# Loading the rows of x once, writing low parts over raw weights, and dealing out places and loads of the weights anew

## The chip, the cores and the metric

The kernel runs on the 8 cores of one Trainium2 chip, each core with its own copy of the same program and its own inputs. The metric is the device time of the slowest core in microseconds (us). Each core computes the outputs of 64 of the 512 positions and sees, padded with zeros in front, the positions up to its own.

## The reference

One layer of a streaming encoder on x of shape (1, 512, 1024), in float32:

```python
hn = rms_norm(x, norm_mix)
gq, gk, gv, glr, og, aq, ak, av = split(hn @ w_in)      # 3088 columns
h = x + concat([gla_group(gq, gk, gv, glr, ..., og),    # linear attention, 4 heads
                band_attention(aq, ak, av, rel_bias)]) @ w_out   # 8 heads
h = h + peer_ffn(rms_norm(h, norm_ffn), peer_wq, peer_subkeys, peer_u, peer_v)
gate = sigmoid(rms_norm(h, norm_ple) @ w_ple_gate)
out = rms_norm(h + (p @ w_ple) * gate, final_norm)
```

peer_ffn picks, for each position and each of 8 heads, 16 of 16,384 experts, reads the two rows of 1024 numbers of each (u and v), and adds gelu(u . x) times a gate times v.

## The kernel before

**Weights.** All weight matrices but the small ones are cut into 28 units of 1024 x 256 (1 MiB each): 0 to 5 are keys and queries of both attentions, 6 and 7 the GLA values (`U_GV`), 8 and 9 the output gate, 10 and 11 the attention values (`U_AV`), 12 to 15 `w_out`, 16 to 23 `peer_wq` (a pair for each of four rounds), 24 to 27 `w_ple_gate` (27 is `LAST`). Units 0, 2 and 4 come with x in the first loads. Each other unit is loaded whole into a raw place (L356). For units in `SPLITS` ScalarE writes a high part (`high`, L845, or `high_gate`), VectorE the low part, raw minus high (`low`, L1077), and TensorE multiplies by both. Units 6, 7 and 18 to 23 are used raw.

**Places.** `RAWS` says which raw place holds which units in turn, `PAIRED` and `split_at` where high and low parts go; before, a low part has a place of its own. A unit may be loaded when the one before it in its place is done with: for most of them SP waits for `low_done`, as the raw data are no longer needed once the low part is made.

**The order of loads** is written out by hand in the SP program (L358 to L427): one in-order queue, each load behind the waits written before it. The rows of x are loaded at the start as `XR` (L363), squared in place on ScalarE for their norm (L882), and their room goes to units 11 and 6. They are loaded a second time as `XA` (L395) once the attention scores are done, and TensorE's `mix_x` (L628) multiplies them with the GLA scores.

**Stages.** TensorE runs: projections of x (L555), values, queries (to L528), GLA scores (L599), attention scores (L611 to L613), rest of the values and the gate units 8 and 9, `mix_x` and `mixed_values` in turn (L628, L639), transposes (L657), attention output (L669), `w_out` (L527, L528), the first query units 16 and 17, key scores (L715), the queries of round 1 (L736: unit 18, then 19), with the embedding product between (L725). Then come 64 experts per position (`PAIRS`): GpSimd (POOL) gathers for expert j one row of `uv` per partition, 1 MiB in all, into `row[j % 6]` (L487), VectorE multiplies (L1404), ScalarE takes the gelu (L1022), VectorE makes a diagonal matrix (L1409), TensorE adds (L784). Gather j waits until expert j - 6 has been added. After the last comes the gate stage and the output.

**Order on POOL** ahead of the gathers: gather 0 needs the first expert number, gathers 1 to 5 further numbers; gather 3 also waits for `s_h0_used`, gather 4 for the product of unit 18 (`q_t, 1, 0`), because unit 18 lies in its row (`UNIT_ROW`). Gather 5 waits for nothing more.

Of the kernel before, what the change touches and what calls it, by code (L numbers as in the profile page):

```python
# [29 lines left out]
CHUNK = 64  # L30
# [50 lines left out]
RING, DIAGS, H_ROW, UNIT_ROW = 6, 4, 3, 4  # L81
# [71 lines left out]
def build(nc, ins, out):  # L153
# [17 lines left out]
    def own(name, shape, dt=F32):  # L171
# [42 lines left out]
    VA = at("att_values", [P, NT, ATT_W], w_at)  # L214
    XR = [at(f"x_rows{t}", [P, D], w_at + 8 * KB * (10 + t // 2) + t % 2 * 4 * KB) for t in range(NT)]
    XA = [at(f"x_rows_again{t}", [P, D], (a + 40 * KB, b)[t // 2] + t % 2 * 4 * KB) for t in range(NT)]
    split_at = {n: [w_at + 8 * KB * j for j in pair] for n, pair in PAIRED.items()} | {
        U_AV: (a + 40 * KB, a + 32 * KB), 14: (b + 8 * KB, c + 8 * KB), 16: (a + 8 * KB, a + 16 * KB), 17: (a + 24 * KB, a)}
    wh = {n: at(f"w_high{n}", [P, ND, UC], where[0], F32R) for n, where in split_at.items()}
    wl = {n: at(f"w_low{n}", [P, ND, UC], where[1], F32R) for n, where in split_at.items()}  # L220
# [6 lines left out]
    mixed_at = cursor[0]  # L227
    raw_at = {"row": a + 8 * KB * UNIT_ROW, "keys": b, "mixed0": mixed_at, "mixed1": mixed_at + 8 * KB}
    raw = {n: at(f"w_raw{n}", [P, ND, UC], raw_at[place] if place in raw_at else w_at + 8 * KB * place) for n, place in PLACE.items()}
    mixed_end = mixed_at + 16 * KB  # L230
    GZ, W2 = at("glr_split", [P, SEQ], cursor[0], F32R), at("gate_w2_split", [P, QK_W], cursor[0] + 2 * KB, F32R)
    M2 = own("mixed_split", [P, ND, 2 * CHUNK], F32R)
# [14 lines left out]
    assert cursor[0] >= mixed_end  # L247
# [49 lines left out]
    s_xa = [sem(f"x_loaded_again{t}") for t in range(NT)]  # L297
# [1257 lines left out]
```

## Time and profile before

| | |
|---|---|
| median of 3 runs | 370.73 us (369.82 to 370.75) |
| the profiled execution | 368.84 us |
| its span (core 7, the slowest) | 367.1 us |
| spans of the 8 cores | 361.6 to 367.1 us |
| busy in the span | PE 299.4 us (82%), VectorE 245.1 (67%), ScalarE 125.4 (34%), POOL 100.1 (27%) |
| bytes moved by DMA | 106.60 MB, mean 290 GB/s |
| loads of raw units | 25, 9.8 us from issue to landing (median) |
| gathers | 62 whole ones, 13.2 us from issue to landing (median) |

The profile is that of core 7 unless another core is named. Times run from the first instruction of the core. PE is TensorE's matmul engine; a granted clock of 1.00 is full speed. Queue q1 holds the loads that SP issues, queue q0 the gathers that POOL issues; both use the same 16 DMA engines.

### The profile page before, as it was taken

What the parts mean: (1) busy time and instruction counts of PE and PEld (TensorE: products, weight loads), DVE (VectorE), ACT (ScalarE), POOL (GpSimd) and SP (SyncE); (2) the same over time, 40 slices, a digit from 0 to 9 for tenths busy, and PEclk for the clock granted to TensorE, in tenths of its full rate; (3) what the DMA queues carried; (4) which work ended last, traced back from release to release, by engine and by line L of the source; (5) the groups of instructions that cost most, each with busy time, mean ns of one, the idle gap of its engine ahead of it and who ended that gap; (6) DMA issues with size and microseconds to landing.
All of it is one profiled execution on the core that took longest, in us unless ns stands there. A gap on an engine that the chain in (4) does not pass through costs nothing.

```text
span 367.1 us, 4368 instructions; the slowest of 8 cores (361.6 to 367.1 us)
## 1 busy us (share of the span) xinstructions
PE 299.4 (82%) x1472; PEld 204.6 (56%) x1472; DVE 245.1 (67%) x684; ACT 125.4 (34%) x244; POOL 100.1 (27%) x104
## 2 busy tenths in 40 slices
PE   4999999997999999977669995677965686566794
PEld 3888899977899898822223662224722222122384
DVE  1762399899555739556886559865868867887515
ACT  3675278636634434200130010422002224330163
POOL 3220009400000003443333243243333353325004
PEclk9899999999899999999898999999999999999998
DMA  7999848729983989999999999999999999999500
GB/s 184 309 350 319 254 185 322 275 91 312 325 294 129 329 260 342 334 347 339 344 340 345 347 326 334 333 325 343 344 337 345 341 345 328 324 325 338 224 2 29
DMA packets 17973, 106.60 MB, mean 290 GB/s; under 512 B 2464, under 2 KB 3616, under 8 KB 6688
## 3 DMA queue, kind: packets, MB, share of 16 engines
q0 software_dynamic: 9504, 67.11, 53.7%
q1 hardware_dynamic: 8448, 39.21, 32.4%
q8 instruction: 12, 0.20, 0.2%
q14 instruction: 9, 0.07, 0.1%
HBM read 106.06 MB, written 0.26 MB: 290 GB/s over the span
## 4 chain that ended last, share of the span: by engine, by line
PE 46%; DMA 27%; DVE 17%; ACT 6%; issue 3%; POOL 1%; SPq 0%; DVEq 0%; POOLq 0%; ACTq 0%
DMA expert_row<-uv,expert 21%; PE bank L555 9%; PE bank L784 8%; DVE expert_row L1404 6%; PE bank L628 4%; PE bank L736 4%; DMA x_rows_again<-x 3%; PE bank L527 2%; DMA expert_row<-uv,last_expert_parts 2%; DVE diag L1409 2%; PE bank L528 2%; PE bank L639 2%; DVE hit L1382 2%; PE bank L538 2%; DMA gains_t<-gains_t 2%
## 5 line engine op out<-in xcount | busy, mean ns | idle before, releaser
L784 PE MATMUL bank<-expert_row,diag 128*128 128x512 f32 x256 | 125.7, 621 | 53.9 <-DVE diag L1409 53.2
L784 PEld LDWEIGHTS bank<-expert_row,diag 128*128 128x128 f32 x256 | 45.0, 193 | 125.9 <-issue 124.3
L487 POOL DMA_INDIRECT expert_row<-uv,expert x62 | 69.7, 1124 | 129.1 <-PE bank L784 111.9
L1404 DVE SCALAR_TENSOR_TENSOR expert_row<-expert_row,xf 128x1024 f32<-128x1024 f32 x64 | 78.2, 1222 | 31.1 <-DMA expert_row<-uv,expert 30.7
L1022 ACT ACTIVATE gelu<-acts 128x1 f32<-128x1 f32 x64 | 13.1, 204 | 151.4 <-DVE expert_row L1404 151.3
L1409 DVE TENSOR_SCALAR diag<-dup,gelu,gate 128x128 f32<-128x128 f32 x64 | 27.2, 424 | 24.7 <-ACT gelu L1022 24.0
L1077 DVE TENSOR_TENSOR w_low<-w_raw,w_high 128x2048 fp32r<-128x2048 f32 x13 | 30.1, 2315 | 4.3 <-ACT w_high L845 4.3
L845 ACT ACTIVATE w_high<-w_raw 128x2048 fp32r<-128x2048 f32 x13 | 24.6, 1910 | 2.2 <-PE bank L628 2.2
L736 PEld LDWEIGHTS bank<-h_gained_t,w_raw 128*128 128x128 f32 x192 | 22.9, 192 | 3.8 <-issue 3.8
L736 PE MATMUL bank<-h_gained_t,w_raw 128*128 128x64 f32 x192 | 22.6, 272 | 0.0
L527 PE MATMUL bank<-w_high,own_split 128*128 128x256 f32 x88 | 22.2, 289 | 0.3 <-DVE w_low L1077 0.2
L528 PE MATMUL bank<-w_low,own_split 128*128 128x256 f32 x88 | 21.5, 281 | 0.0
L628 PE MATMUL bank<-gla_scores_t,x_rows_again 128*128 128x256 f32 x64 | 17.0, 416 | 1.9 <-DMA x_rows_again<-x 1.9
L515 PE MATMUL bank<-w_high,xg_t_high 128*128 128x256 f32 x64 | 18.3, 287 | 0.0
L516 PE MATMUL bank<-w_low,xg_t_high 128*128 128x256 f32 x64 | 18.1, 283 | 0.0
L517 PE MATMUL bank<-w_high,xg_t_low 128*128 128x256 f32 x64 | 18.1, 283 | 0.0
L527 PEld LDWEIGHTS bank<-w_high,own_split 128*128 128x128 f32 x88 | 16.6, 188 | 1.1 <-DVE w_low L1077 0.7
L471 POOL COPY x_own_t<-x_own_t_in 128x512 f32<-128x512 f32 x1 | 0.6, 608 | 60.5 <-PE bank L528 60.5
L465 POOL TENSOR_SCALAR bias<-valid,bias_far 128x320 f32<-128x320 f32 x4 | 8.3, 2085 | 31.7 <-DMA bias<-bias_near 31.7
L528 PEld LDWEIGHTS bank<-w_low,own_split 128*128 128x128 f32 x88 | 16.6, 189 | 0.0
L555 PE MATMUL bank<-xg_t_high,first_high 128*128 128x512 f32 x48 | 13.1, 410 | 3.2 <-ACT first_high L877 3.2
L1100 DVE TENSOR_TENSOR first_low<-x_t_first_weights,first_high 128x768 fp32r<-128x768 f32 x8 | 7.7, 956 | 11.4 <-ACT first_high L877 11.4
(225 smaller groups left out, 482.2 us busy)
## 6 DMA issues: line engine op xcount, KB each, us to landing
w_raw<-weights SPq DMA_DIRECT2D x25, 1024.0 KB, 9.8
x_t_first_weights<-first SPq DMA_DIRECT2D x8, 640.0 KB, 12.3
x_rows<-x SPq DMA_DIRECT2D x4, 512.0 KB, 19.5
x_rows_again<-x SPq DMA_DIRECT2D x4, 512.0 KB, 7.7
w_ple<-w_ple SPq DMA_DIRECT2D x2, 512.0 KB, 7.5
keys_t<-keys_t SPq DMA_DIRECT2D x1, 1024.0 KB, 12.7
expert_row<-uv,expert POOLq DMA_INDIRECT x62, 13.2
bias<-bias_near SPq DMA_DIRECT2D x1, 384.0 KB, 5.0
```

The costliest lines, as they stand in the source:

```text
L487: nc.gpsimd.indirect_dma_start(row[j % RING][:], None, ins["uv"], bass.IndirectOffsetOnAxis(ap=expert[:, j:j + 1], axis=0)).then_inc(s_row ...
L515: mm(o, XH[:, d, tok[t]], wh[s][:, d, :], start=(d == 0), stop=False)
L527: mm(o, split[:, d, :], wh[n][:, d, :], start=(opens and d == which[0]), stop=False)
L528: last = mm(o, split[:, d, :], wl[n][:, d, :], start=False, stop=(ends and d == which[-1]))
L555: last = mm(ps.at(name)[:], (FH if u_high else FL)[:, u, d, col], x[:, d, :], start=(d == 0 and made is s_hi0), stop=(d == ND - 1 and made ...
L628: last = mm(ps.at(("ax", d))[:, 0:UC], XA[t][:, d * P:(d + 1) * P], AT[:, :, t * CHUNK:(t + 1) * CHUNK], start=(t == 0), stop=(t == NT - 1))
L736: last = mm(ps.at(name)[:, side * CHUNK:(side + 1) * CHUNK], raw[n][:, d, side * DK:(side + 1) * DK], HT[:, d, :], start=(d == 0), stop=(d ...
L784: last = mm(acc[half][:], diag[j % DIAGS][:], row[j % RING][:, D + half * SEQ:D + (half + 1) * SEQ], start=False, stop=(j == PAIRS - 1))
L845: A(wh[n][:], raw[n][:], ACT.Copy).then_inc(s_hi, 1)
L1077: V_.tensor_tensor(wl[n][:], raw[n][:], wh[n][:].bitcast(F32), ALU.subtract).then_inc(s_lo, 1)
L1404: V_.scalar_tensor_tensor(out=u, in0=u, scalar=1.0, in1=XF[:], op0=ALU.mult, op1=ALU.mult, accum_out=acts[:, j:j + 1]).then_inc(s_dot, 1)
L1409: V_.tensor_scalar(diag[j % DIAGS][:], dup[:], gel[:, j:j + 1], gate[:, j:j + 1], ALU.mult, ALU.mult)\
```

## The change

- `XR` is no longer overwritten: the squares go to a tile of their own (`squares`), each after the one before it; `mix_x` reads `XR`; the second load and its tiles `XA` are gone. Places 10 and 11, where `XR` lies, hold nothing else until unit 22 and 23.
- A low part is written over its raw unit (`wl` has the address of `raw`), and the high part goes to the place that `HIGH_AT` names. So a place comes free when the products with the unit are done, and the SP waits name banks that are full (`ps.is_full`).
- Places are dealt out anew: units 16, 17, 18, 13 and 19 lie in rows of the expert ring (`row1`, `row3`, `row4`, `row5`), 24 in `keys`.
- The order and the waits of the loads are new, from unit 11 on. Gather 5 now waits for the product of unit 19 (`q_t, 1, 1`), as gather 4 does for that of unit 18.
- `low` loses two waits of its own (units 14 and 17); ScalarE's order of work stays, with other waits in `freed`.

```diff
-RAWS = {0: (U_AV, LAST), 1: (1, 8, 14, 20), 2: (3, 9, 15, 21), 3: (5, 13, 17, 23), 10: (U_AV + 1, 12, 16, 22), 11: (U_GV, 19),
-        "row": (U_GV + 1, 18), "keys": (26,), "mixed0": (24,), "mixed1": (25,)}
+RAWS = {0: (U_AV, 9), 1: (1, U_GV, 26), 2: (3, U_GV + 1, LAST), 3: (5, 12, 25), 4: (14,), 7: (U_AV + 1, 20), 8: (21,), 9: (8, 15),
+        10: (22,), 11: (23,), "row1": (16,), "row3": (17,), "row4": (18,), "row5": (13, 19), "keys": (24,)}
-PAIRED = {1: (4, 7), 3: (5, 8), 5: (6, 9), U_AV + 1: (4, 7), 8: (5, 8), 9: (6, 9), 12: (4, 7), 13: (5, 8), 15: (6, 9),
-          24: (4, 7), 25: (5, 8), 26: (6, 9), LAST: (1, 2)}
+HIGH_AT = {1: 4, 3: 5, 5: 6, U_AV + 1: 8, 8: 4, 9: 5, 12: 6, 13: 0, 15: 5, 24: 6, 25: 0, 26: 9, LAST: 5}
...
+    wl = {n: at(f"w_low{n}", [P, ND, UC], place_at[PLACE[n]], F32R) for n in wh}
...
             sp.dma_start(p_t[:].rearrange("p k t -> p (k t)"), ins["p_t"]).then_inc(s_pt_in, 16)
-            sp.wait_ge(s_ssq, NT)
+            sp.wait_ge(*ps.is_full("ak1"))
             unit(U_AV + 1)
-            unit(U_GV)
+            unit(8)
             sp.wait_ge(*ps.is_full("glr"))
             sp.wait_ge(s_xo, ND)
             sp.dma_start(BIAS[:, :, FAR:SEQ], ins["bias_near"]).then_inc(s_bias, 16)
-            sp.wait_ge(*low_done(1))
-            unit(8)
-            sp.wait_ge(*low_done(3))
+            sp.wait_ge(*ps.is_full("gq"))
+            unit(U_GV)
+            sp.wait_ge(*ps.is_full("aq0"))
+            unit(U_GV + 1)
+            sp.wait_ge(*ps.is_full(("av", 0, NT - 1)))
             unit(9)
-            sp.wait_ge(*low_done(5))
-            unit(13)
-            sp.wait_ge(*low_done(U_AV + 1))
+            sp.wait_ge(*ps.is_full("aq1"))
             unit(12)
-            sp.wait_ge(*ps.is_full(("av", 0, NT - 1)))
-            unit(U_GV + 1)
             sp.wait_ge(s_chain_d, 6)
...
             sp.wait_ge(*ps.is_full(("score", HP - 1)))
-            for t in range(NT):
-                sp.dma_start(XA[t][:], ins["x"][t * P:(t + 1) * P, :]).then_inc(s_xa[t], 16)
-            sp.wait_ge(*low_done(8))
-            unit(14)
-            sp.wait_ge(*low_done(9))
-            unit(15)
+            unit(13)
             for h in range(HP):
                 sp.wait_ge(*ps.was_read(("score", h)))
...
-            sp.wait_ge(*low_done(12))
-            unit(16)
-            sp.wait_ge(*low_done(13))
-            unit(17)
-            sp.wait_ge(*low_done(15))
-            unit(21)
+            sp.wait_ge(*ps.is_full("og0"))
+            for n in (15, 14, 16, 17, 20, 21):
+                unit(n)
+            sp.wait_ge(*ps.is_full(("ax", ND - 1)))
+            unit(22)
+            unit(23)
             sp.wait_ge(*ps.is_full("gla_o"))
+            unit(26)
+            unit(LAST)
+            sp.wait_ge(*ps.is_full("pv1"))
             unit(18)
+            unit(24)
+            sp.wait_ge(*ps.is_full("wo0"))
+            unit(25)
+            sp.wait_ge(*ps.is_full("wo1"))
             unit(19)
-            sp.wait_ge(*low_done(14))
-            unit(20)
-            sp.wait_ge(*low_done(16))
-            unit(22)
-            sp.wait_ge(*low_done(17))
-            unit(23)
-            sp.wait_ge(*ps.is_full("pv1"))
-            unit(LAST)
-            unit(26)
-            sp.wait_ge(*ps.is_full("wo3"))
-            sp.wait_ge(s_x2l, 4)
-            unit(24)
-            sp.wait_ge(s_xi_moved, 1)
-            sp.wait_ge(*ps.is_full(("q_t", 0, 1)))
-            unit(25)
...
-                if j == UNIT_ROW:
-                    pool.wait_ge(*ps.is_full(("q_t", 1, 0)))
+                if j in (4, 5):
+                    pool.wait_ge(*ps.is_full(("q_t", 1, j - 4)))
...
-                        pe.wait_ge(s_xa[t], 16)
+                        pe.wait_ge(s_x[t], 16)
...
-                A(XR[t][:], XR[t][:], ACT.Square, accum_out=ssq[:, t:t + 1]).then_inc(s_ssq, 1)
+                if t:
+                    act.wait_ge(s_ssq, t)
+                A(squares[:], XR[t][:], ACT.Square, accum_out=ssq[:, t:t + 1]).then_inc(s_ssq, 1)
```

## Rows read from the trace of the kernel before

**Rows 1.** Spans and mean granted TensorE clocks of two of the cores

```profile
core 0: 366.2 us, clock 0.959
...
core 7: 367.1 us, clock 0.977
```

**Rows 2.** Core 7 by stretches: length, PE, PEld, VectorE, ScalarE, POOL, clock, DMA share, GB/s

```profile
88.00:98.00 10.00, 8.07 (x38) 6.87 (x37) 6.03 (x13) 6.88 (x10) 0.00 (x0) 0.83 0.99 305
...
110.00:116.00 6.00, 6.00 (x50) 5.79 (x50) 1.64 (x3) 2.80 (x3) 0.00 (x0) 1.00 0.04 16
...
118.00:128.00 10.00, 9.48 (x79) 9.08 (x78) 7.66 (x10) 4.53 (x9) 0.00 (x0) 1.00 1.00 348
...
130.00:140.00 10.00, 9.96 (x92) 9.07 (x91) 4.24 (x25) 2.43 (x8) 0.00 (x0) 1.00 0.92 302
140.00:146.00 6.00, 6.00 (x49) 5.28 (x47) 5.69 (x44) 3.93 (x6) 3.10 (x3) 1.00 1.01 351
146.00:346.00 200.00, 146.06 (x475) 68.28 (x475) 142.80 (x479) 38.56 (x117) 71.81 (x63) 0.98 0.99 336
```

**Rows 3.** POOL's timeline: gathers 0, 5 and 6 of core 7, gather 0 of core 0

```profile
140.18 1.22 POOL L487 DMA_INDIRECT expert_row<-uv,expert  x1 [11.05 <-DVE expert L1342]
...
151.07 1.93 POOL L487 DMA_INDIRECT expert_row<-uv,expert  x1 [0.27 <-issue]
157.52 1.73 POOL L487 DMA_INDIRECT expert_row<-uv,expert  x1 [4.52 <-PE bank L784]
...
139.66 1.22 POOL L487 DMA_INDIRECT expert_row<-uv,expert  x1 [11.03 <-DVE expert L1342]
```

**Rows 4.** DMA queues of core 7 (packets, MB, share), from 140 to 145, then from 145 to 147

```profile
q1 hardware_dynamic: 246, 1.76, 99.7%
...
q0 software_dynamic: 37, 0.30, 55.7%
```

**Rows 5.** SP's timeline of core 7: start, length, what was issued, how many

```profile
87.57 0.33 SPq L402 DMA_DIRECT2D keys_t<-keys_t  x1
...
115.09 0.80 SPq L356 DMA_DIRECT2D w_raw<-weights  x2
...
128.44 1.27 SPq L356 DMA_DIRECT2D w_raw<-weights  x3
```

**Rows 6.** TensorE's timeline of core 7, where `mix_x` begins

```profile
90.95 2.34 PE L628 MATMUL bank<-gla_scores_t,x_rows_again 128*128 128x256 f32 x5 [1.93 <-DMA x_rows_again<-x]
```

**Rows 7.** Core 7 by stretches, around that wait

```profile
89.00:91.00 2.00, 0.07 (x2) 0.08 (x1) 1.90 (x6) 2.00 (x4) 0.00 (x0) 1.00 1.00 293
91.00:92.00 1.00, 1.00 (x3) 0.83 (x4) 0.48 (x1) 0.98 (x3) 0.00 (x0) 0.55 0.92 336
```

**Rows 8.** Lines L611 and L657, first to last start: core 7, core 1, core 0

```profile
L611 PE MATMUL bank<-att_k_high,att_q_high x4: 396/398/475, 76.4 to 78.6; 128*128 128x512 f32 x4
...
L657 PE MATMUL bank<-ident,att_scores x16: 272/273/280, 113.6 to 116.1; 128*128 128x128 f32 x16
...
L611 PE MATMUL bank<-att_k_high,att_q_high x4: 396/398/475, 73.2 to 75.4; 128*128 128x512 f32 x4
...
L657 PE MATMUL bank<-ident,att_scores x16: 272/273/280, 107.5 to 110.0; 128*128 128x128 f32 x16
...
L611 PE MATMUL bank<-att_k_high,att_q_high x4: 392/392/470, 78.2 to 80.4; 128*128 128x512 f32 x4
...
L657 PE MATMUL bank<-ident,att_scores x16: 272/273/280, 113.1 to 115.6; 128*128 128x128 f32 x16
```

**Rows 9.** Core 0: queue q0 from 140 to 292.5, and the stretch behind it

```profile
q0 software_dynamic: 6798, 49.53, 95.2%
...
292.50:295.50 3.00, 0.94 (x3) 0.11 (x1) 2.50 (x14) 0.20 (x1) 2.54 (x2) 1.00 0.97 317
```

**Rows 10.** ScalarE's timeline of core 7 between the products of `mix_x`

```profile
104.60 1.90 ACT L845 ACTIVATE w_high<-w_raw 128x2048 fp32r<-128x2048 f32 x1
109.46 0.48 ACT L943 ACTIVATE gla_mixed_x_t<-bank,gains_t 128x256 f32<-128x256 f32 x1 [2.96 <-PE bank L628]
```

More of the change, by code:

```diff
@@ L68 @@
 SPLITS = (U_AV, 1, 3, 5, U_AV + 1, 8, 9, 12, 13, 15, 16, 14, 17, *range(U_GATE, N_UNITS))
-RAWS = {0: (U_AV, LAST), 1: (1, 8, 14, 20), 2: (3, 9, 15, 21), 3: (5, 13, 17, 23), 10: (U_AV + 1, 12, 16, 22), 11: (U_GV, 19),
-        "row": (U_GV + 1, 18), "keys": (26,), "mixed0": (24,), "mixed1": (25,)}
+RAWS = {0: (U_AV, 9), 1: (1, U_GV, 26), 2: (3, U_GV + 1, LAST), 3: (5, 12, 25), 4: (14,), 7: (U_AV + 1, 20), 8: (21,), 9: (8, 15),
+        10: (22,), 11: (23,), "row1": (16,), "row3": (17,), "row4": (18,), "row5": (13, 19), "keys": (24,)}
 PLACE = {n: place for place, units in RAWS.items() for n in units}
-PAIRED = {1: (4, 7), 3: (5, 8), 5: (6, 9), U_AV + 1: (4, 7), 8: (5, 8), 9: (6, 9), 12: (4, 7), 13: (5, 8), 15: (6, 9),
-          24: (4, 7), 25: (5, 8), 26: (6, 9), LAST: (1, 2)}
+HIGH_AT = {1: 4, 3: 5, 5: 6, U_AV + 1: 8, 8: 4, 9: 5, 12: 6, 13: 0, 15: 5, 24: 6, 25: 0, 26: 9, LAST: 5}
 G_MIX, G_FFN, G_PLE, G_FINAL = 0, ND, 2 * ND, 3 * ND
 FOUND = TOPK // 2
-RING, DIAGS, H_ROW, UNIT_ROW = 6, 4, 3, 4
+RING, DIAGS, H_ROW = 6, 4, 3
 PARTED = 2
@@ L213, in build @@
               for i, part in enumerate(("high", "low"))]
-    VA = at("att_values", [P, NT, ATT_W], w_at)
+    VA = at("att_values", [P, NT, ATT_W], a + 32 * KB)
     XR = [at(f"x_rows{t}", [P, D], w_at + 8 * KB * (10 + t // 2) + t % 2 * 4 * KB) for t in range(NT)]
[L216 to L220, printed above, removed]
+    place_at = {"keys": b} | {f"row{j}": a + 8 * KB * j for j in range(RING)} | {j: w_at + 8 * KB * j for j in range(SLOTS)}
+    raw = {n: at(f"w_raw{n}", [P, ND, UC], place_at[place]) for n, place in PLACE.items()}
+    wh = {n: at(f"w_high{n}", [P, ND, UC], place_at[place], F32R) for n, place in HIGH_AT.items()} | {
+        n: at(f"w_high{n}", [P, ND, UC], where, F32R) for n, where in
+        ((U_AV, a + 40 * KB), (14, b + 8 * KB), (16, a + 16 * KB), (17, a))}
+    wl = {n: at(f"w_low{n}", [P, ND, UC], place_at[PLACE[n]], F32R) for n in wh}
     ident, dup, ones = own("ident", [P, P]), own("dup", [P, P]), own("ones", [P, SEQ])
@@ L225, in build @@
     X2 = own("own_split", [P, ND, 2 * CHUNK], F32R)
[L227 to L230, printed above, removed]
     GZ, W2 = at("glr_split", [P, SEQ], cursor[0], F32R), at("gate_w2_split", [P, QK_W], cursor[0] + 2 * KB, F32R)
+    squares = at("squares", [P, D], cursor[0])
     M2 = own("mixed_split", [P, ND, 2 * CHUNK], F32R)
@@ L246, in build @@
     RM, w2 = own("gla_rms", [P, QK_W]), own("gate_w2", [P, QK_W])
-    assert cursor[0] >= mixed_end
     HT = own("h_gained_t", [P, ND, CHUNK])
@@ L296, in build @@
     s_raw = {place: sem(f"raw_loaded_{place}") for place in RAWS}
-    s_xa = [sem(f"x_loaded_again{t}") for t in range(NT)]
     s_hi, s_gate_hi, s_lo = sem("weights_high"), sem("gate_weights_high"), sem("weights_low")
@@ L624, in mix_x @@
                     for t in range(NT):
-                        pe.wait_ge(s_xa[t], 16)
+                        pe.wait_ge(s_x[t], 16)
                 pe.wait_ge(*ps.is_free(("ax", d)))
                 for t in range(NT):
-                    last = mm(ps.at(("ax", d))[:, 0:UC], XA[t][:, d * P:(d + 1) * P], AT[:, :, t * CHUNK:(t + 1) * CHUNK],
+                    last = mm(ps.at(("ax", d))[:, 0:UC], XR[t][:, d * P:(d + 1) * P], AT[:, :, t * CHUNK:(t + 1) * CHUNK],
                               start=(t == 0), stop=(t == NT - 1))
@@ L834, in _ @@
             A = nc.scalar.activation
-            freed = {1: ["ak1"], 3: ["ak1"], 5: ["ak1"], U_AV: [], U_AV + 1: ["gq"], 8: ["aq0"], 9: ["aq1"], 12: [("av", 1, NT - 1)],
-                     13: ["og0"], 15: ["og1"], 14: [("ax", ND - 1)], 16: [("av", 1, NT - 1)], 17: [("av", 1, NT - 1)],
-                     24: ["wo0"], 25: ["wo1"], 26: ["wo3"], LAST: [("q_t", 2, 0), ("q_t", 2, 1)]}
+            freed = {1: "ak1", 3: "ak1", 5: "ak1", U_AV + 1: "ak1", 8: "gq", 9: "aq0", 12: "aq1", 13: "og1", 15: "og1",
+                     14: ("ax", ND - 1), 16: ("av", 1, NT - 1), 17: "gla_o", 24: "wo0", 25: "wo1", 26: "wo3", LAST: "wo3"}
             def high(n):
                 act.wait_ge(*raw_ready(n))
-                for name in freed[n]:
-                    act.wait_ge(*ps.is_full(name))
+                if n in freed:
+                    act.wait_ge(*ps.is_full(freed[n]))
                 A(wh[n][:], raw[n][:], ACT.Copy).then_inc(s_hi, 1)
@@ L850, in high_gate @@
                     act.wait_ge(*raw_ready(n))
-                    for name in freed[n]:
-                        act.wait_ge(*ps.is_full(name))
+                    act.wait_ge(*ps.is_full(freed[n]))
                 for d in range(half * ND // 2, (half + 1) * ND // 2):
@@ L1072, in low @@
                 dve.wait_ge(*high_done(n))
-                if n == 14:
-                    dve.wait_ge(*ps.is_full(("p_t", HP - 1)))
-                elif n == 17:
-                    dve.wait_ge(*ps.is_full("gla_o"))
                 V_.tensor_tensor(wl[n][:], raw[n][:], wh[n][:].bitcast(F32), ALU.subtract).then_inc(s_lo, 1)
```

## The prediction

> **What bounds the kernel now.** I read the spans of the cores first. The time is that of the slowest core, so a gain on core 7 alone ends at core 0, 0.9 us below it [rows 1]; each step is therefore worked out for both. Then the busy times by stretches. From 146 to 346 the DMA engines are 0.99 busy at 336 GB/s, while VectorE works 142.80 us of the 200 and TensorE 146.06 [rows 2]. 64 gathers of 1 MiB are 67.1 MB, and 67.1 MB at 336 GB/s are 199.7 us: the expert stage lasts as long as its bytes take, 3.12 us for each gather. It can end sooner only if its bytes begin to flow sooner. So the question is what holds the first gather back.
>
> POOL's timeline and the DMA queues answer it. Core 7 issues gather 0 at 140.18, core 0 at 139.66 [rows 3]. But from 140 to 145 the queue of the SP loads has 99.7% of the engines' time to itself, and only between 145 and 147 do the gathers take over, with 0.30 MB there [rows 4]. I put the effective start of the gathers at 146.0, on core 0 about the same: nearly 6 us after they were asked for, behind weights that were still to come. Those weights are late for a reason. The engines stand at a share of 0.04 from 110 to 116 [rows 2]; SP issues the next two units at 115.09 and three more only at 128.44 [rows 5]. Nine units, 9.44 MB, are loaded after 116.
>
> The second holdup is on TensorE. On core 7 `mix_x` waits 1.93 us for the second load of x [rows 6]: TensorE is busy 0.07 of 2 us, and then the granted clock is 0.55 of full speed, close to the lower of its two levels (1.2 of 2.4 GHz) [rows 7].
>
> **The change part by part.** *The second load of x goes.* TensorE finds its rows there. What that is worth is read from the way between the attention scores (L611) and the transposes (L657), which holds this wait, the slow clock behind it and whatever waits come up in their stead. It is 113.6 - 76.4 = 37.2 us on core 7, 113.1 - 78.2 = 34.9 on core 0, and 107.5 - 73.2 = 34.3 on core 1, which shows no wait for x [rows 8]. So core 7 gains 2.9 us and core 0 0.6, in all that follows up to the issue of gather 0: 140.18 - 2.9 = 137.3 and 139.66 - 0.6 = 139.1.
>
> *The loads are dealt out anew.* After the keys (issued at 87.57 [rows 5]) the new program has keys and x_own (1.25 MiB) and units 15, 14, 16, 17, 20, 21, 22, 23, 26, 27, 18, 24, 25, 19: 15.25 MiB or 15.99 MB. SP issues six units at once when `og0` is full, which is before the keys are issued, so they stand behind them without a pause. The rest needs `ax7`, `gla_o`, `pv1`, `wo0`, `wo1`. `ax7` is full near 109, shortly before the transposes at 113.6 - 2.9 = 110.7 [rows 8]; the 7.6 MB ahead of it take the engines 23.5 us, to 112.1, so the pause of 110 to 116 is gone, and each later wait is over with at least one unit still queued. The loads then run through. Their rate is the mean over the stretches in which q1 alone was at work: (305 x 10 + 348 x 10 + 302 x 10 + 351 x 6) / 36 = 324 GB/s [rows 2]. Their start is 1 us after the issue, as the loads issued at 115.09 have done almost nothing by 116. So q1 is empty at 88.6 + 15.99 / 0.324 = 88.6 + 49.4 = 138.0 on core 7, and 1.8 us later, 139.8, on core 0, which is that much behind at L611 [rows 8]. Bounds: 302 GB/s gives 52.9 us and 141.5, 351 gives 45.6 and 134.2.
>
> *What a gather needs before its bytes flow.* The trace of before never shows it bare. From below it is the 1 us of an SP load. From above it is 2.4 us: on core 0, at 292.50, 48 gathers (50.33 MB) had been issued and 49.53 MB had arrived, so the engines had 0.80 MB left, 2.4 us at 336 GB/s, when the next gather was issued, and still were 0.97 busy [rows 9]. I take 2.4, as POOL's own instruction already takes 1.22 of it [rows 3]. The gathers then start at the later of two times: on core 7 max(138.0, 137.3 + 2.4) = 139.7, on core 0 max(139.8, 139.1 + 2.4) = 141.5.
>
> *The sum.* Core 7: 146.0 - 139.7 = 6.3 us, 367.1 - 6.3 = 360.8. Core 0: 146.0 - 141.5 = 4.5 us, 366.2 - 4.5 = 361.7. Core 0 is now the slowest, and the span falls by 367.1 - 361.7 = 5.4 us. The profiled execution of 368.84 becomes 363.4; it lies 1.9 under the median of 370.73, so the median becomes 365.3.
>
> *Edits that I cost at nothing.* Unit 16 arrives after 1.25 + 3 MiB, 4.46 MB at 305 GB/s: 88.6 + 14.6 = 103.2. ScalarE would split it at 104.60 - 2.9 = 101.7, so it waits 1.5 us; behind it in ScalarE's order stands the copy of 109.46, due at 106.6, and the split takes 1.90, so it must begin by 104.7 [rows 10]. That slack of 1.5 us is the cover; past it each us of lateness falls on `mixed_values` and so on TensorE, and the same time again if its clock drops. Unit 15 has about the same slack. The squares in a tile of their own wait for each other by a semaphore; the norm is read long before TensorE gets through the first projections. Low parts written in place are the same instructions on the same sizes; I bound them at nothing from both sides, since VectorE reads and writes as much. Unit 11 is asked for later, but split only after `gq`. Gather 5, issued at 151.07 before, must now wait until unit 19's product, which ends before gather 6's 157.52 by at least one expert's adding, near 155.3, on the shifted scale near 152.4 [rows 3]. With five gathers in front the engines are supplied until 139.7 + 15.6 = 155.3: 2.9 us later, against the 2.4 that a gather needs. If that cover is gone it costs what is missing, at most 1 us on core 0. Behind gather 5 on POOL stands gather 6, which waits for expert 0 anyway.
>
> A rule on the queues speaks against this sum. From 140 to 145, with three gathers issued, q1 kept 99.7% [rows 3, 4]. The Trainium skill (DMA: Bandwidth & Descriptors, Queues, rings and completion order) has each DMA engine take turns between the queues that it has work for; by that rule, the gathers were not ready before 145, and the sum is that of the first rival, 2.8 us where mine is 5.4.
>
> **The rivals.** *The 5 us are the gather's own.* If the engines do share, 145.2 - 140.18 = 5.0 us is the time that a first gather needs, and the weights in front cost little. Then core 7 starts at 137.3 + 5.0 = 142.3 and ends at 363.4, core 0 at 144.1 and 364.3: 2.8 us less, 367.9. For it: the start of the gathers was never seen without the weights. Against it: the 2.4 us of rows 9. Chance 0.06.
>
> *The ring gives it back.* The gathers start 6.3 us earlier, but TensorE and VectorE only 2.9 (core 0: 4.5 and 0.6), so 3.4 to 3.9 us of the ring's slack are used up, and rows 9 show a moment with none to spare. If the engines that use the rows become the bound for good, only TensorE's own gain is left: core 0 at 365.6, core 7 at 364.2, 1.5 us less, 369.2. Against it: VectorE is busy 142.80 of 200 us [rows 2], so it catches up between its bursts. Chance 0.10.
>
> *The change does not do what it says:* a wait of another kind, say for a place, keeps SP's pauses, and core 0, which gains only 0.6 by x, stays near 370.7. For it: the new waits name banks in mid-chain. Chance 0.06.
>
> *Slower.* The run of 15.99 MB now ends with unit 19, without which POOL does not issue gather 5. If q1 gets less than 15.99 / (146.0 - 88.6) = 279 GB/s, it ends later than before. At 250 it takes 64 us, to 152.6: 6.6 us lost, 377.3. Against it: the lowest rate of a busy stretch is 302 [rows 2], and 2.1 MB less are moved. With the late units of rows 10 in it, chance 0.06.
>
> **How the numbers follow.** The forecast has 0.72. Its own ends: a gather that needs 1 us makes core 0 start at 140.1 and end at 360.3, 363.9 in the median; q1 at 302 GB/s makes it start at 143.3, end at 363.5, and give 367.1. The spread of the runs before, 0.9 us, extends the low end to 363.0, and the first rival the high end to 368.4. That leaves out the last three, 0.22, of which the ring's half is partly inside. A measurement can tell 0.3%, 1.1 us: faster means under 369.6. That is the forecast, the first rival and six tenths of the ring's: 0.84; same 0.10, slower 0.06.
>
> **What would show it.** No load `x_rows_again`; `mix_x` (L628 before) follows the gate units at once, at full clock; L611 to L657 near 34.3 us on all cores; a DMA share of 0.9 or more from 90 to 138 with no pause at 110; SP's last unit issued near 125; gather 0 near 137.3 on core 7, with q0 at full rate by 140; 3.12 us per gather after that. It is wrong if q0 starts 5 us after gather 0 though q1 is empty, if the DMA share falls in the expert stage, or if ScalarE waits for raw units 15 to 17 long enough for TensorE to pause.

## Result and profile after the change

The changed kernel takes 365.18 us (median of 10 runs, 364.66 upwards), the kernel before 370.74 us beside it; the ratio is 0.9862, 95% interval 0.9838 to 0.9885. A second set of runs on the same terms gave 365.53 us and 0.9852 [0.9815, 0.9888]. The forecast was 365.3 us, a gain of 5.4. The profiled execution took 365.15 us, so here profile and median agree, whereas the profile of before lay 1.9 us under its median. In some executions of either kernel the cores of one half of the chip run at a lower granted clock and take longer; the medians count them, while the ratios and the core columns of the table below leave them out.

Spans and clocks of the same two cores as in [rows 1]:

```profile
core 0: 363.3 us, clock 0.970
...
core 7: 361.9 us, clock 0.975
```

Core 0 is the slowest, as forecast, but at 363.3 instead of 361.7, and only just: core 6 has 363.2, and in a second profile of the same kernel (below) it is core 7 with 363.3. The way between scores and transposes, which answers to [rows 8], on core 7 (first and last start stand behind the durations):

```profile
L592 PE MATMUL bank<-att_k_high,att_q_high x4: 392/392/471, 75.9 to 78.0; 128*128 128x512 f32 x4
...
L638 PE MATMUL bank<-ident,att_scores x16: 272/272/278, 110.1 to 112.6; 128*128 128x128 f32 x16
```

That is 110.1 - 75.9 = 34.2 us, where it was 37.2; core 0 has 34.2 too, and all eight cores lie between 34.1 and 34.3. `mix_x` (L609 now) starts with no wait and at full clock: 64 matmuls at a median of 379 ns.

SP's timeline of core 0, and core 0 by stretches with the columns of [rows 2]:

```profile
88.67 0.33 SPq L391 DMA_DIRECT2D keys_t<-keys_t  x1
...
89.52 35.94 SPq L352 DMA_DIRECT2D w_raw<-weights  x14
```

```profile
110.00:116.00 6.00, 6.00 (x56) 5.98 (x55) 3.90 (x7) 3.78 (x4) 0.00 (x0) 1.00 0.99 350
116.00:137.00 21.00, 20.29 (x178) 19.20 (x177) 12.44 (x32) 7.63 (x19) 0.61 (x1) 1.00 0.99 338
137.00:140.00 3.00, 3.00 (x17) 1.87 (x15) 2.93 (x29) 1.15 (x2) 1.22 (x1) 1.00 0.75 311
140.00:145.00 5.00, 5.00 (x44) 4.80 (x43) 4.65 (x30) 3.26 (x7) 1.87 (x2) 1.00 0.90 298
145.00:147.00 2.00, 2.00 (x11) 1.25 (x10) 1.83 (x18) 0.00 (x0) 0.24 (x1) 1.00 1.03 242
147.00:150.00 3.00, 3.00 (x29) 3.00 (x28) 1.15 (x2) 0.00 (x0) 1.65 (x2) 1.00 0.93 281
150.00:160.00 10.00, 9.29 (x46) 5.86 (x45) 5.57 (x11) 2.69 (x6) 4.23 (x4) 1.00 0.99 324
146.00:346.00 200.00, 152.20 (x479) 69.83 (x477) 141.48 (x465) 38.97 (x118) 69.12 (x63) 0.96 0.97 328
```

All 14 units go out in one run of 35.94 us, the last near 125. The pause of [rows 2] is gone: the DMA share from 110 to 116 is 0.99 on core 0 and 1.02 on core 7, where it was 0.01 and 0.04. The loads are done about 139.9 on core 0 and 136.6 on core 7 (forecast 139.8 and 138.0). Now the gathers: POOL's timeline of core 0, which answers to [rows 3], then its queues from 137 to 140 and from 140 to 145, which answer to [rows 4]:

```profile
138.28 1.22 POOL L468 DMA_INDIRECT expert_row<-uv,expert  x1 [11.02 <-DVE expert L1319]
...
146.76 0.94 POOL L468 DMA_INDIRECT expert_row<-uv,expert  x1 [3.53 <-PE bank L751]
148.00 0.95 POOL L468 DMA_INDIRECT expert_row<-uv,expert  x1 [0.30 <-issue]
153.85 0.94 POOL L468 DMA_INDIRECT expert_row<-uv,expert  x1 [4.90 <-PE bank L717]
155.62 0.94 POOL L468 DMA_INDIRECT expert_row<-uv,expert  x1 [0.84 <-PE bank L765]
```

```profile
q1 hardware_dynamic: 130, 0.92, 73.4%
...
q0 software_dynamic: 196, 1.47, 88.8%
```

In the packets of the trace, the first one of a gather starts at 140.63 on core 0 and at 138.62 on core 7: 2.35 and 1.95 us after gather 0's issue (lead, below). In the kernel before it was 5.11 and 4.99 us. But the first gathers are slow. From 145 to 147 they move 242 GB/s at a share of 1.03: the engines are busy, and each packet takes longer (a packet of 8 KB about 560 ns against 385 later). The 328 GB/s of the stretch 146 to 346 are not to be set against the 336 of [rows 2]: the last gather has landed at 342.3 here, so nearly 4 us of that stretch hold no gathers. Up to 342 the rate is 334, against 337 on core 7 of the kernel before.

Means over the eight cores of the profiled executions: gather 0 is issued at 137.1 before and 136.7 after, the lead is 5.1 and 2.3 us, and 63.9 MiB of gathers take 199.9 and 201.0 us from the first packet.

### The profile page after: what moved, and what is told of

The parts are those of the page before. It is cut to its first block, busy times and chain, and to the rows that moved or that the text cites. A ratio compares the mean times of both kernels' runs of the same rounds, so it can differ in the third digit from the quotient of the medians.

```text
span 363.3 us, 4363 instructions; the slowest of 8 cores (359.3 to 363.3 us)
## 1 busy us (share of the span) xinstructions
PE 303.0 (83%) x1472; PEld 205.4 (57%) x1472; DVE 244.3 (67%) x684; ACT 125.1 (34%) x244; POOL 99.0 (27%) x104
## 4 chain that ended last, share of the span: by engine, by line
PE 36%; DVE 27%; DMA 25%; ACT 7%; issue 4%; DVEq 0%; SPq 0%; ACTq 0%; POOLq 0%
DMA expert_row<-uv,expert 24%; PE bank L536 10%; DVE expert_row L1381 7%; PE bank L765 6%; PE bank L609 3%; DVE diag L1386 3%; PE bank L508 2%; DVE w_low L1054 2%; PE bank L717 2%; PE bank L509 2%; PE bank L620 2%; DVE hit L1359 2%; DMA gains_t<-gains_t 2%; DVE w_low L1060 2%; ACT gelu L1003 1%
## 5 line engine op out<-in xcount | busy, mean ns | idle before, releaser
L765 PE MATMUL bank<-expert_row,diag 128*128 128x512 f32 x256 | 130.1, 641 | 47.4 <-DVE diag L1386 47.1
L765 PEld LDWEIGHTS bank<-expert_row,diag 128*128 128x128 f32 x256 | 46.2, 197 | 122.5 <-issue 121.2
L468 POOL DMA_INDIRECT expert_row<-uv,expert x62 | 67.4, 1086 | 130.6 <-PE bank L765 108.7
L1386 DVE TENSOR_SCALAR diag<-dup,gelu,gate 128x128 f32<-128x128 f32 x64 | 26.4, 412 | 27.5 <-ACT gelu L1003 26.1
L1054 DVE TENSOR_TENSOR w_low<-w_raw,w_high 128x2048 fp32r<-128x2048 f32 x13 | 30.1, 2315 | 9.7 <-ACT w_high L825 9.7
L717 PEld LDWEIGHTS bank<-h_gained_t,w_raw 128*128 128x128 f32 x192 | 22.9, 192 | 3.8 <-issue 3.8
L717 PE MATMUL bank<-h_gained_t,w_raw 128*128 128x64 f32 x192 | 22.6, 272 | 0.0
L446 POOL TENSOR_SCALAR bias<-valid,bias_far 128x320 f32<-128x320 f32 x4 | 9.2, 2297 | 32.4 <-DMA bias<-bias_near 32.4
L609 PE MATMUL bank<-gla_scores_t,x_rows 128*128 128x256 f32 x64 | 15.3, 384 | 0.0
```

What stands on the lines that cost most here:

```text
L468: nc.gpsimd.indirect_dma_start(row[j % RING][:], None, ins["uv"], bass.IndirectOffsetOnAxis(ap=expert[:, j:j + 1], axis=0)).then_inc(s_row ...
L609: last = mm(ps.at(("ax", d))[:, 0:UC], XR[t][:, d * P:(d + 1) * P], AT[:, :, t * CHUNK:(t + 1) * CHUNK], start=(t == 0), stop=(t == NT - 1))
L717: last = mm(ps.at(name)[:, side * CHUNK:(side + 1) * CHUNK], raw[n][:, d, side * DK:(side + 1) * DK], HT[:, d, :], start=(d == 0), stop=(d ...
L765: last = mm(acc[half][:], diag[j % DIAGS][:], row[j % RING][:, D + half * SEQ:D + (half + 1) * SEQ], start=False, stop=(j == PAIRS - 1))
L1054: V_.tensor_tensor(wl[n][:], raw[n][:], wh[n][:].bitcast(F32), ALU.subtract).then_inc(s_lo, 1)
L1386: V_.tensor_scalar(diag[j % DIAGS][:], dup[:], gel[:, j:j + 1], gate[:, j:j + 1], ALU.mult, ALU.mult)\
```

## Experiments

Each kernel ran beside the kernel before on the same chip. The table holds, over the executions of a kernel, the mean span of the eight cores, the slowest core (median), and the mean difference inside a pair of cores (0 and 1, 2 and 3, 4 and 5, 6 and 7); "lead" is the mean over the cores of one profiled execution, from gather 0's issue to its first packet.

```
kernel                       time    mean core  slowest  pair diff.  lead
before (3 chips)      370.2-371.2  365.2-365.4  368.4-369.4  4.0-4.3  5.1
after                      365.18      361.5     363.3      2.5      2.3
after_again                365.53      361.9     363.7      2.2      2.3
e1 x loaded again          366.70      361.7     365.0      3.9      2.3
e2 loads held back         371.50      365.4     369.8      6.0      4.8
e3 both                    372.69      365.9     370.9      7.6      5.0
e4 ring free               365.41      361.3     363.6      3.4      2.3
e7 unit 16 earlier         365.74      361.7     363.9      2.7      2.4
e8 2.1 MB less (after)     366.15      362.0     364.1      2.8      2.3
e9 1.05 MB more            366.64      362.4     364.6      2.7      3.2
e10 w_ple behind x (bef.)  370.71      365.5     368.9      4.7      5.1
e11 half units (before)    371.49      364.8     369.6      6.9      4.4
e12 gate units late        366.51      362.2     364.7      2.7      2.4
e13 2 units less (before)  368.40      362.5     366.6      4.2      2.3
```

### The two parts undone one by one

**x loaded again.** The second load of x put back into the changed kernel, into the same tiles:

```
             sp.wait_ge(*ps.is_full(("score", HP - 1)))
+            sp.wait_ge(s_ssq, NT)
+            for t in range(NT):
+                sp.dma_start(XR[t][:], ins["x"][t * P:(t + 1) * P, :]).then_inc(s_xa[t], 16)
             unit(13)
...
-                        pe.wait_ge(s_x[t], 16)
+                        pe.wait_ge(s_xa[t], 16)
```

> The changed kernel, with x loaded a second time (into the same tiles) once the attention scores are done, and mix_x waiting for it. Theory of the bytes (the expert stage ends when its bytes allow): 2.1 MB more in front of the gathers move the end of the SP loads from about 139 to 145, the gathers start then and not near 140.6, and on the late cores TensorE waits 1 to 2 us for x again: 369.5 to 370.7. Rival (only TensorE's wait for x was worth something, the weights in front of the gathers cost nothing): 0.6 to 2.9 us more than the changed kernel, 366 to 368.

366.70 us, ratio 0.9884 [0.9857, 0.9911]: the rival's time, and nearly 3 us under the theory's. The 2.1 MB cost nothing that the mean core shows, for they go out before the keys, where the engines had idle time: the DMA share of core 0 from 80 to 90 is 0.81 here and 0.33 in the changed kernel. The mean core and the lead stay as after. What comes back is TensorE's wait, and it falls on one core of each pair: 2.9 us on core 0, 2.7 on core 2, 2.6 on core 4, 2.5 on core 7; cores 3, 5 and 6 have none, core 1 0.5. Core 0's TensorE timeline at the wait, and core 0 by stretches behind it:

```profile
92.82 1.62 PE L613 MATMUL bank<-gla_scores_t,x_rows 128*128 128x256 f32 x3 [2.89 <-DMA x_rows<-x]
```

```profile
90.00:92.00 2.00, 0.00 (x0) 0.00 (x0) 1.81 (x6) 2.00 (x3) 0.00 (x0) 0.95 1.03 305
92.00:94.00 2.00, 1.18 (x3) 1.03 (x4) 1.57 (x1) 1.95 (x3) 0.00 (x0) 0.50 0.88 303
94.00:96.00 2.00, 2.00 (x7) 1.55 (x6) 0.72 (x1) 0.00 (x0) 0.00 (x0) 0.50 1.06 340
96.00:98.00 2.00, 2.00 (x11) 1.91 (x9) 0.00 (x0) 0.00 (x0) 0.00 (x0) 0.50 0.98 284
98.00:100.00 2.00, 2.00 (x9) 1.75 (x9) 0.42 (x1) 1.33 (x3) 0.00 (x0) 0.84 1.04 359
```

TensorE does nothing from 90 to 92, then works for nearly 6 us at a clock of 0.50, its lower level. On cores 2, 4 and 7 the granted clock stays at 1.00 through the wait and behind it. The way from scores to transposes is 116.6 - 77.3 = 39.3 us there and 36.1 to 36.2 on the other three late cores, 34.2 to 34.3 on the other four. The spans follow: 366.3, 365.5, 363.8 and 365.0 on the late cores, 360.4, 361.3, 359.6 and 360.5 on their partners. So the wait for x is a matter of the slowest core: it is worth 1.2 to 1.5 us of the time and nothing in the mean. (These are six executions, from 364.94 to 368.09 us, and the intervals of the two ratios overlap, so the size is a rough one.)

**Loads held back.** Units 22, 23, 26 and 27 are asked for only when `pv1` is full, so that a pause comes back (on core 0 the DMA share is 0.03 from 116 to 120):

```
-            sp.wait_ge(*ps.is_full(("ax", ND - 1)))
+            sp.wait_ge(*ps.is_full("pv1"))
             unit(22)
```

> The changed kernel, x loaded once, but units 22, 23, 26, 27 are asked for only when pv1 is full, so that the pause of the queue after unit 21 is there again. Theory of the bytes: the SP loads end near 145, the gathers start there and not at 140.6, 4.4 us later; if the slow gathers 1 to 3 of the changed kernel run at full rate again because they queue up, some 2 us of that come back: 367.0 to 369.5. Rival (a first gather needs 5 us of its own, or the engines take turns between the queues): no change, 365.2.

371.50 us, ratio 1.0028 [1.0009, 1.0047]: above both ranges. The lead is back at 4.4 to 5.2 us on all cores, and the mean core is where it was before, 3.9 us above the changed kernel (365.4 against 361.5). The rest is a mishap of this edit: unit 19 lands so late that TensorE waits for it (L717), 4.0 us on core 6 and 3.8 on core 0, and the gathers run dry. Two things can be read from it. First, core 0's queues from 137 to 140 and from 142 to 145; gather 0 was issued at 137.61:

```profile
q1 hardware_dynamic: 144, 1.04, 101.1%
```

```profile
q0 software_dynamic: 56, 0.46, 50.4%
q1 hardware_dynamic: 80, 0.55, 47.4%
```

The gathers do not wait until q1 is empty. They start 4.73 us after the issue, with 1.46 MB of loads still to come, and then the two queues share the engines in halves. Second, the stretch 160 to 169 of cores 6 and 7, two cores of a pair:

```profile
160.00:169.00 9.00, 9.00 (x21) 4.22 (x21) 4.69 (x7) 0.74 (x4) 5.71 (x5) 0.84 0.75 242
160.00:169.00 9.00, 6.71 (x21) 2.46 (x20) 5.91 (x21) 0.94 (x5) 2.81 (x3) 1.00 1.00 401
```

Core 6, short of work, moves 242 GB/s, and core 7 takes 401; together 643, against two times 341 when both are at it. Cores 0 and 1 (251 and 404) and cores 4 and 5 (299 and 383) show the same: one core of a pair gets what the other leaves.

**Both undone together.**

> Both edits in one: x loaded a second time and waited for, and the pause of the loads back. Places, low parts over raw weights and gather 5's wait stay as changed. If the two holdups are all that the change removed, it takes what the kernel before takes: 370.0 to 371.5. Rival (something else in the change, the low parts in place or the places, gives part of the gain): under 369.

372.69 us, ratio 1.0063 [1.0041, 1.0086], above both: the late units of the second edit now hit the core that the wait for x has already put behind, and the pair difference is 7.6 us. That is over 2 us more than the kernel before, so this run doesn't show that the two holdups are all that the change removed. The two losses, 1.2 to 1.5 and over 6 us, add up to more than the change's gain, so e2 oversizes its part; e13 below has the cleaner size.

### What held the first gather back

**Two units less in the kernel before.** GpSimd sets units 26 and 27 to zero, and their loads are left out:

```
-            unit(LAST)
-            unit(26)
...
+            pool.wait_ge(*ps.is_full("pv1"))
+            for n in (LAST, 26):
+                nc.gpsimd.memset(raw[n][:], 0.0).then_inc(s_raw[PLACE[n]], 16)
```

> The kernel before without the loads of units 26 and 27, which GpSimd sets to zero instead: 2.1 MB, 6.2 us, less in front of the gathers, in loads of the usual size; the x reload and its wait stay. Theory (most of the five us from gather 0's issue to its first packet were the weights in front): the lead falls to 2.0 to 3.5 us and the time by 2.5 to 4.4 us, 366.8 to 368.7. Rival (the five us are the gather's own): lead 5.0, and at most the 1.4 us of shared bytes are won: 369.8 to 371.2.

368.40 us, ratio 0.9928 [0.9901, 0.9956]: the theory's time. The lead falls to 1.9 to 2.9 us. On core 7 gather 0 is issued at 142.29, q1 is down to 4.3% between 144 and 145, and from 145 to 148 the gathers are at work:

```profile
q0 software_dynamic: 91, 0.75, 78.0%
```

The mean core gains 2.8 us, from 365.3 to 362.5, as much as its lead loses (5.1 - 2.3 = 2.8). The agreement is not exact: the lead is known from single profiles only, and between those two the mean core falls by 2.0 us. The slowest core gains only 2.2 us (368.8 on that chip to 366.6) and the pair difference stays at 4.2, as the wait for x is still there (1.8 to 2.8 us on cores 1, 3, 5 and 7). So these are two separate things: the weights in front move all cores, the wait for x moves the later core of a pair.

**Half units in the kernel before**, four of them (22, 23, 26, 27), loaded by half and the rest set to zero:

```
+            sp.wait_ge(s_zero, 1)
-            unit(22)
+            unit(22, 2)
```

> The kernel before, in which only the first half of units 22, 23, 26 and 27 is loaded and the rest set to zero by GpSimd: 2.1 MB less in front of the gathers, the x reload and its wait stay. Theory (three of the five us from gather 0's issue to its first packet were the weights in front): the lead falls from 5.0 to 2.0 to 3.2 us, and the time by 3.0 to 4.4 us, to 366.3 to 367.7. Rival (the five us are the gather's own): lead 5.0, and at most the 0.48 MB that shared the engines with the gathers are won, 1.4 us: 369.3 to 370.7.

371.49 us, ratio 0.9999 [0.9971, 1.0027]. It did not do what it was made for. Half a unit has rows of 4 KB instead of 8 KB, and on core 7 from 134 to 137 the engines moved only 0.42 MB at a share of 73.8%, 139 GB/s; on the late cores q1 ended at 151 to 156. Those four cores had leads of 5.1 to 5.5 us with about 1 MB left in q1 at the first packet, the other four 3.1 to 3.9 us with 0.2 to 0.5 MB left. It says nothing on the time, but the lead goes with what q1 still holds. Here is gather 0 of the eight cores in all 14 profiled executions:

```
MB left in q1 when gather 0 is issued   gathers   lead in us: mean (lowest to highest)
under 0.7                                    54      2.3 (1.9 to 3.5)
0.7 to 1.1                                   10      2.6 (1.9 to 3.1)
1.1 to 1.6                                    7      2.9 (2.1 to 3.9)
1.6 to 1.8                                    9      4.3 (3.6 to 5.1)
1.8 to 2.5                                   24      5.1 (4.3 to 5.5)
2.9 to 3.2                                    8      4.8 (4.4 to 5.3)
```

A backlog costs up to 3 us of lead and then no more: from about 1.8 MB to the 3.2 MB seen here, the gather gets in after some 5 us. The backlog is not all: leads of 3.0 to 3.5 us stand in the first line too, two of them with q1 empty for over 3 us (e8 below). What makes these is open. The kernel before had 1.75 to 2.2 MB left, the changed one 0 to 0.6.

**More bytes in the changed kernel.** w_ple is loaded a second time behind unit 25:

```
+            for k in range(KE):
+                sp.dma_start(w_emb[k][:], ins["w_ple"][:, k * D:(k + 1) * D]).then_inc(s_emb, 16)
             sp.wait_ge(*ps.is_full("wo1"))
```

> w_ple is loaded a second time behind unit 25 of the changed kernel: 1.05 MB, 3.1 us, more in SP's queue. Theory (the stage ends when its bytes are moved): the engines stood idle only 0.7 to 2 us before the first gather's bytes, so 1.1 to 2.4 us are added, 366.3 to 367.6, and on the cores on which the queue still holds loads at gather 0's issue its first packet comes 4.5 to 5.2 us after the issue. Rival: the gathers' start is set by their issue alone and the 1.05 MB slip in between: 365.2 to 365.7.

366.64 us, 1.1 more than the changed kernel beside it (365.53): the low end of the theory. The intervals of the two ratios, 0.9868 [0.9827, 0.9909] and 0.9852, overlap; the mean core is 0.5 us later, the slowest 0.9. The leads are 2.1 to 4.3 us, shorter than expected, with 1.2 to 1.8 MB left at the issue. 3.1 us of bytes cost about one, since the rest fell into time in which the engines had nothing to do.

**Less bytes in the changed kernel.** Of units 18, 19, 24 and 25 only the first half is loaded (the same edit as above):

> Of units 18, 24, 25 and 19 of the changed kernel only the first half is loaded, the other half is set to zero by GpSimd: 2.1 MB, 6.2 us, less in SP's queue before the gathers. Theory: since the change the first gather is bound by its own issue, which TensorE's chain sets, and no longer by the weights in front; the queue is empty about 6 us before gather 0 and the time stays at 364.7 to 365.5. Rival: the last loads still hold it (they ended within 2 us of its issue on most cores, and on cores 3 and 5 it took 3 us instead of 2): then all cores show a lead of 1.9 to 2.0 us and the time is 363.6 to 364.4.

366.15 us, ratio 0.9870 [0.9828, 0.9912] against 0.9852: no gain. On core 0 q1 ends at 131.8 instead of 139.9, gather 0 is issued at 136.80 and its lead is 1.91. On cores 1 and 2 q1 ends at 133.9 and 134.0, and the leads are 3.07 and 3.22 all the same. Five idle us ahead of gather 0 buy nothing: since the change the start is bound by the issue of gather 0, which waits for VectorE's search for the first experts (the wait on L1319 in POOL's timeline above), and no longer by the loads.

**Gate units asked for late** in the changed kernel, when they were before:

```
-            unit(24)
-            sp.wait_ge(*ps.is_full("wo0"))
-            unit(25)
             sp.wait_ge(*ps.is_full("wo1"))
             unit(19)
+            sp.wait_ge(*ps.is_full("wo3"))
+            unit(24)
+            sp.wait_ge(*ps.is_full(("q_t", 0, 1)))
+            unit(25)
```

> The changed kernel in which units 24 and 25 are asked for when they were before, at wo3 and at q_t(0, 1), and last; units 18 and 19 keep their place ahead of them. The bytes are the same. Theory (engines' time): the queue runs dry near 133, so 24 and 25 lie mostly in idle time and end near 141 to 143: 365.8 to 367.0, with leads of 2 to 3.5 us. Rival (it is the late asking of these two that held the first gather back before): leads of 4.5 to 5.2 us and 367.5 to 369.5.

366.51 us, leads of 1.9 to 3.1 us: the theory. Asking late for the last two alone is not what held the gather back; what was still queued behind the earlier pauses is the reading that is left, and e13 bears it out.

**w_ple behind x** in the kernel before:

```
             sp.wait_ge(s_chain_d, 6)
-            for k in range(KE):
-                sp.dma_start(w_emb[k][:], ins["w_ple"][:, k * D:(k + 1) * D]).then_inc(s_emb, 16)
...
             sp.dma_start(XI_IN[:].rearrange("p d t -> p (d t)"), ins["x_own_t"]).then_inc(s_xi, 16)
+            for k in range(KE):
+                sp.dma_start(w_emb[k][:], ins["w_ple"][:, k * D:(k + 1) * D]).then_inc(s_emb, 16)
```

> The kernel before with w_ple (1.05 MB) loaded behind x_own instead of ahead of the second load of x: the same bytes, x 3 us earlier. Theory (the wait for x hits the later core of each pair and throws it back): no core waits for x, the way from scores to transposes is 34.3 to 34.9 us on all cores, the mean over the cores stays within 0.7 us, the slowest core gains 1 to 2 us, and the time is 369.2 to 370.2. Rival (the weights in front of the gathers are the bound, whatever TensorE does): 370.7 to 371.4.

370.71 us, ratio 1.0007 [0.9989, 1.0026]. The waits for x did not go: 2.3 us on core 0, 2.0 on core 2, 2.1 on core 4, 2.9 on core 7. x is asked for only when the scores are made and w_ple was not in its way, so this run tells nothing of either theory, except that again one core of each pair waits.

### What else might cost time in the changed kernel

**Ring free.** `h_mixed` and unit 19 get other places (unit 19 is now asked for when `wo2` is full), so that gathers 3 and 5 wait for nothing but their rows' numbers:

```
-4: (14,), ... "row5": (13, 19)
+4: (14, 19), ... "row5": (13,)
...
-                if j == H_ROW:
-                    pool.wait_ge(s_h0_used, 1)
-                    for g in range(2):
-                        pool.wait_ge(*ps.was_read(f"gain{g}"))
-                if j in (4, 5):
-                    pool.wait_ge(*ps.is_full(("q_t", 1, j - 4)))
+                if j == 4:
+                    pool.wait_ge(*ps.is_full(("q_t", 1, 0)))
```

> The changed kernel with the ring freed: h_mixed lies in the room of mixed_split and unit 19 in the place of unit 14 (asked for when wo2 is full), so gather 3 waits for no h_mixed and gather 5 for no product. In the changed kernel gathers 1 to 3 took 3.4 to 4.2 us each and not 3.1, with only 1.3 to 2 gathers outstanding. Theory of depth (the rate falls when too few gathers are queued): 2.5 or more outstanding, full rate from the first, 1.5 to 2 us less, 363.2 to 363.8. Rival (the packets are slow at that time for a reason outside the queue): no change, 365.2.

365.41 us, ratio 0.9868 [0.9839, 0.9897]: the rival. Gather 3 goes out at 142.98 on core 0 instead of 146.76 and gather 5 at 145.66 instead of 153.85, and it buys nothing. The late issue of these two is not what makes the first gathers slow: from 145 to 154 the eight cores move 2483 GB/s together, between the two profiles of the changed kernel (2320 and 2519, below).

**Unit 16 earlier.** The order of the six units is 15, 16, 17, 14, 20, 21:

> The changed kernel with unit 14 loaded behind 15, 16 and 17 instead of between 15 and 16, so that unit 16 lands 3 us earlier. In the changed kernel ScalarE waits 3.4 us for unit 16 and TensorE never pauses for it. Theory (the wait is slack): ScalarE's wait for unit 16 falls below 1 us and the time stays, 364.9 to 365.9. Rival (the wait is handed on): up to 1.5 us less, 363.7 to 364.5.

365.74 us, ratio 0.9863 [0.9843, 0.9882]: no change in time, as the theory has it. Its other half was missed: core 0's ScalarE still waits 5.0 us for raw units, 2.8 at most (after: 5.3 in all, 3.4 at most), core 7's 1.4. TensorE pauses for none of it in either.

**The changed kernel again.**

> The changed kernel unchanged, as the reference for the runs beside it: 365.2 (364.6 to 366.0). Its profile is of another execution: if the slow stretch of 142 to 154, in which all eight cores moved some 290 GB/s each where 338 is usual, belongs to the program's stage, it stands at the same time again; if it is an event of the chip's memory, it stands elsewhere or is as deep elsewhere.

365.53 us. The sum over the eight cores' GB/s from 145 to 154 is 2320 in the first profile and 2519 in this, against 2706 before and 2725 to 2742 from 170 to 220. The slow stretch stands at the same place in both executions, less deep in the second. In the first profile cores 0 and 7 moved 278 and 272 GB/s in that stretch. The same sum from 145 to 154 in the other runs tells where the slow stretch belongs. The kernel before without two units (e13), with its own places and order of loads, has 2505. The other runs with a mean lead of 4.4 us or more have 2636 (e10), 2655 (e11), 2739 (e2) and 2763 (e3); all others have 2284 to 2591. So it comes with a first gather that finds little in q1, not with the new places.

## Why the prediction was right, and where it was not

- **The stage ends when its bytes are moved:** held. 63.9 MiB took 198.7 to 202.3 us from their first packet on every core of every kernel here but e2 (up to 205.5), whatever came ahead.
- **x not loaded again, way 34.3 on all cores, gather 0 at 137.3 and 139.1:** 34.2, 136.67 and 138.28. Right. e1 shows that the wait acts on one core of each pair, and so on the slowest core.
- **The loads run through, q1 empty at 138.0 and 139.8:** 136.6 and 139.9; no pause at 110, last unit near 125. Right.
- **A bare gather needs 2.4 us, the other 3 were the weights in front:** 1.95 and 2.35 us. Right, and e13 shows it in the kernel before. The first rival (five us of its own) fell: e13, e8, e12 and the changed kernel have means of 2.3 to 2.4.
- **The queue of the SP loads has the engines to itself until it is done:** this picture of before was too simple. A gather issued with 1.8 MB or more in the queue starts about 5 us after its issue, before the queue is empty, and then shares (e2). The Trainium skill (DMA: Bandwidth & Descriptors, Queues, rings and completion order) has each DMA engine take turns between its queues; once the gathers have started, 50.4% and 47.4% in e2 agree. The prediction drew from that rule that the gathers could not have been ready before 145. But e13 shows gathers at work 1.9 to 2.9 us after their issue where little is left in q1. The extra 3 us before the first turn, in which q1 alone is at work, are what a full q1 adds; what makes them stays open.
- **The step that failed: the sum's full rate from the first byte.** It set the start of the gathers against 3.12 us each, and "q0 at full rate by 140". Core 7's first packet came 6.5 us earlier (145.17 to 138.62), as forecast, but 63.9 MiB then took 201.7 us where they had taken 199.8. Core 0 ended at 363.3 where 361.7 was forecast: between the two profiles the term is 1.6 us too large, 3.8 us in the span and not 5.4. Core 0's first packet came 4.1 us earlier (144.77 to 140.63) and not 4.5, and its gathers took 0.9 us longer. The price of the slow first gathers varies: 1.1 us in the mean of the first profile (201.0 against 199.9), nothing in that of the second (199.9). The sign that the prediction named for it, a falling DMA share, would have missed it: the share stays near 1 and the rate falls.
- **The term that was missing:** the sum took one profiled execution of the kernel before as typical, and carried its offset of 1.9 us to the median over unchanged. After the change the offset is zero. That execution was a quick one on all cores, not only on the slowest: its eight spans have a mean of 364.2 us, and none of the 53 executions of the kernel before beside the experiments has a lower one (364.2 and more, 365.2 to 365.4 in the table). The first profile after the change has 362.1, where the table has 361.5. So between the two profiles the mean core falls by 2.1 us and the slowest by 3.8, but over the executions on the chip of after_again the mean core falls by 3.5, and the slowest by 5.7 (369.4 to 363.7). The wait for x doesn't explain this: the slowest core leads the mean by 2.9 us in the profile of before and by 3.2 to 3.9 in the table, by 1.2 and 1.8 after the change, so most of the offset lies in the mean. What made the profiled execution quick is open; e10, with the same loads in another order, has gather 0 issued at 139.0 in the mean of its cores and not at 137.1. The 1.6 us too many in the term and the 1.9 us of offset that vanished cancel to a miss of 0.1 us. The forecast was right in its mechanism, and in its size partly by luck.
- **Ring gives it back:** no. e4 frees the ring, and the time stays.
- **Unit 16, 1.5 us late:** 3.4 on core 0, more than the slack that was computed, yet with no pause of TensorE. That slack was counted too small. Low parts in place cost nothing: 2315 ns a subtraction in both kernels.

What the gain is made of: in the mean core 3.5 to 3.8 us, 2.8 of them with the shorter lead (e13 gains as much without the rest of the change) and the rest not assigned, and on the slowest core another 1.2 to 1.5 from the wait for x (e1). What stays open is why the first gathers are slow until 154 on nearly all cores at once. It is not the ring (e4), not an accident of one execution (after_again) and not the new places or order (e13), and it does not come where the first gather found 1.3 MB or more in q1 on every core (before, e2, e3, e10, e11).

## What to carry to other kernels

A gather that is issued while the queue of the loads is still full pays in lead: here 3 us for 1.8 MB or more, next to nothing under 1 MB; once the queue is that short at the issue, emptying it earlier buys nothing. Where cores share memory, a wait for a load falls on the later core of a pair and makes it later still: judge such a change by the slowest core over many executions, not by one profile. Before an offset between a profile and the median is carried over, compare the profile's mean core with that of other executions. Bytes cost time only where the engines would have been at work: 2.1 MB ahead of an idle stretch cost nothing, 1.05 MB in front of the gathers about one us.

## What the runs showed of the hardware

- Cores 0 and 1, 4 and 5, 6 and 7 are coupled through their transfers: 251 and 404, 299 and 383, 242 and 401 GB/s side by side in e2, 341 each when both stream. The Trainium skill (HBM Reference, Specifications (TRN2)) says that the two cores of a domain share its bandwidth and that one alone goes well above its share; the trace agrees with the first, and shows 401 to 404 beside a partner that takes little, though no core streams alone in these stretches.
- The lead of a first indirect gather grows with what the queue of the loads holds, from 2.3 us to 5, and stops growing at 5 (the table above, up to 3.2 MB).
- Loads with rows of 4 KB moved 139 GB/s at a share of 0.74 on core 7 in e11, but 297 GB/s at 0.76 on core 0 in e8 (128 to 132). The first was a core behind its partner, which moved 351 GB/s in that stretch; the two together are below 2 times 341, so the partner is not the whole cause, and the rest is open.
- In e1 a wait of TensorE of 2.5 to 2.7 us cost 1.8 to 1.9 us of the way on three cores, whose granted clock stayed at 1.00, and one of 2.9 us cost 5.0 on the fourth, with the clock at its lower level (0.50) for nearly 6 us behind it.
